# A decoder step's mixture of experts: experts, further blocks and combining in one block, weighted rows added by the gather

## Chip, cores and metric

One core of a Trainium2 chip runs the whole program. The metric is the device time of one execution in microseconds (us); the median of three runs is 2507.3 (2506.07 to 2510.52).

## What is computed

One layer of a decoder for 1024 prompt tokens and 32 sample tokens (8 sequences of 4), width 1024: a token mixer (gated delta rule beside windowed attention), then a mixture of experts. The change is in the second. Each token gets one of 4 groups, in it two of 8 experts of inner width 512, and one weight for each. Cut from the reference:

```
weights = p_group * top_p / jnp.sum(top_p, axis=-1, keepdims=True)
...
slot_tok = jnp.full((P,), N, jnp.int32).at[dest].set(flat_t[order])
slot_w = jnp.zeros((P,), h.dtype).at[dest].set(flat_w[order])
...
def expert_block(args):
    xblk, e = args
    return (jax.nn.silu(xblk @ w_gate[e]) * (xblk @ w_up[e])) @ w_down[e]
yb = lax.map(expert_block, (xb, block_e)).reshape(P, D)
y = jnp.zeros((N + 1, D), h.dtype).at[slot_tok].add(yb * slot_w[:, None])
...
x = x + gt2 * rmsnorm(f, g_ffn_post)
```

## The kernel before

Everything is float32. Large products split each operand into a high part (fp32r) and the rest, and take three products. The program is a row of blocks; at the end of a block all five engines meet at a barrier. The last five blocks are:

- `out_project` ends the token mixer, leaves the residual stream `c.x1` in SBUF, the normed rows `h2` in HBM (`h2_scratch`) and the router's logits.
- `route` (L2273) is one chain on VectorE (each `step` waits for the one before it, L2352). It finds both experts and weights (`c.weight`, 128 tokens by 9 tiles by 2), gives each (token, choice) pair a slot among 48 blocks of 128 (`c.slot`), and inverts that: `mine` tells for each pair and block whether the pair's slot is in the block (times the token's number, L2426), `lanes` tells the lane in it, and TensorE sums `lanes` by `mine` over 18 groups of pairs into `pids` (L2345), which becomes `c.ids`, the token of each slot. Meanwhile the weights of experts 0 and 1 are loaded.
- `experts` (L2456) runs 33 rounds: one block of 128 slots for each of the 32 experts and one further block. In a round GpSimd gathers 128 rows of `h2` by `c.ids`, TensorE transposes them and does the three products, ScalarE makes the high parts of the weights (L2611), VectorE the low parts (L2669), SyncE loads the next expert's 6 MB, and `store` (L2628) copies the result from PSUM to `ex_y` on ScalarE and issues its transfer to `expert_out_scratch` in HBM. ScalarE waits for the last two stores before the block ends (L2662).
- `overflow_experts` (L2716) takes whatever further blocks are left. Each engine reads their number from SBUF (L2738) and goes five times through a loop (L2739) whose body, three further blocks, stands behind a branch (L2740). SyncE first issues the loads of the output gate and of the last norm's gain (L2749, L2750). With these inputs no further block is left: the branch is taken past the body all five times, on all engines.
- `combine` (L2834), 9 tiles of 128 tokens (the last has 32). GpSimd gathers the first and the second expert's result rows of each token into `y1` and `y2` (L2872, four buffers of each), ScalarE multiplies `y1` by its weight (`first`, L2881), VectorE makes `f = y2 * weight + y1` (L2906), ScalarE takes the root of the mean square of `f` (`root`, L2886 to L2890), VectorE makes `o = f * rs * gate` (L2914) and adds `x1` (L2916), SyncE stores the tile (L2861). 

The order on each engine is written out by hand. In `combine` a tile's gathers wait only for the `f` of four tiles before (L2870); VectorE makes the `f` of a tile before the `o` of the one before.

Of the kernel before, what the change touches and what calls it, by code (L numbers as in the profile page):

```python
# [5 lines left out]
ACT = mybir.ActivationFunctionType  # L6
# [7 lines left out]
P = 128  # L14
# [2258 lines left out]
def route(nc, c, w_gate, w_up, w_down):  # L2273
# [4 lines left out]
    with ExitStack() as ctx:  # L2278
# [17 lines left out]
        mine = k.sb("rt_mine", [P, 2 * NT1, NBLK])  # L2296
        nb, at_lane = k.sb("rt_nb", [P, 2 * NT1]), k.sb("rt_at_lane", [P, 2 * NT1])
        lanes = k.sb("rt_lanes", [P, 2 * NT1, P])
        ppos, pcnt, pov, pids = k.psum("rt_pos_psum"), k.psum("rt_cnt_psum"), k.psum("rt_ov_psum"), k.psum("rt_ids_psum")
        made, vec, exped, ranked, counted, overs, placed = (k.sem("rt_" + n) for n in (  # L2300
            "made", "dve", "exped", "ranked", "counted", "overs", "placed"))
        bc = lambda ap, n: ap.unsqueeze(2).to_broadcast([P, NT1, n])
        MADE = 8
        with nc.Block() as block:
# [27 lines left out]
            def _(pe):  # L2332
# [8 lines left out]
                for m in range(2 * NT1):  # L2341
                    if m % NT1 == 0:
                        pe.wait_ge(vec, ROUTE_STEPS - 1 + m // NT1)
                    r = P if m // 2 < NT else NS
                    last = nc.tensor.matmul(pids[:, 0:NBLK], lanes[0:r, m, :], mine[0:r, m, :], start=(m == 0), stop=(m == 2 * NT1 - 1))  # L2345
                last.then_inc(placed, 1)

            @block.vector
            def _(dve):
# [76 lines left out]
                step(v.tensor_tensor(mine[:].rearrange("p (t n) b -> p t n b", n=2), mine[:].rearrange("p (t n) b -> p t n b", n=2),  # L2426
# [5 lines left out]
                assert steps[0] == ROUTE_STEPS, steps[0]  # L2432
                dve.wait_ge(placed, 1)
                step(v.tensor_copy(c.ids[:], pids[:, 0:NBLK]))

# [20 lines left out]
def experts(nc, c, w_gate, w_up, w_down):  # L2456


    with ExitStack() as ctx:
# [4 lines left out]
        wh = [k.sb(f"ex_wh{u}", [P, 4, FF], F32R) for u in range(HR)]  # L2464
        idx = [k.sb(f"ex_idx{b}", [P, 1], U32) for b in range(2)]
        seen = k.sb("ex_seen", [1, 1])
        x, y = ([k.sb(f"ex_{n}{b}", [P, D]) for b in range(2)] for n in ("x", "y"))
        xh, xl = (k.sb(f"ex_{n}", [P, D], F32R) for n in ("xh", "xl"))
        th, two, gu = (k.sb("ex_" + n, [P, FF]) for n in ("th", "two", "gu"))
        ah, al = (k.sb("ex_" + n, [P, FF], F32R) for n in ("ah", "al"))  # L2470
# [5 lines left out]
            "used", "w_high", "w_low", "idx", "turned", "x_high", "x_low", "tanhed", "two", "prod", "aturned", "a_high", "a_low", "y_copied"))  # L2476

# [26 lines left out]
        with nc.Block() as block:  # L2504
            @block.sync
            def _(sp):
# [23 lines left out]
                downs(NR - 2, 1, over)  # L2530

            @block.gpsimd
            def _(pool):
# [14 lines left out]
                gather(NR - 1, 0)  # L2548

            @block.tensor  # L2550
            def _(pe):
# [51 lines left out]
                downs(NR - 1, 0)  # L2603

            @block.scalar
            def _(act):
# [108 lines left out]

def overflow_experts(nc, c, g_post, w_gate, w_up, w_down):  # L2716


    with ExitStack() as ctx:
        k = Kit(nc, ctx)  # L2720
        wg, wu = k.sb("ov_wg", [P, KD, FF]), k.sb("ov_wu", [P, KD, FF])
        wd = k.sb("ov_wd", [P, FF // P, D])
        idx = k.sb("ov_idx", [P, 1], U32)
        seen = k.sb("ov_seen", [1, 1])
        x, xT, y = (k.sb("ov_" + n, [P, D]) for n in ("x", "xT", "y"))
        th, two, gu, actT = (k.sb("ov_" + n, [P, FF]) for n in ("th", "two", "gu", "actT"))
        TT = [k.psum(f"ov_T{b}") for b in range(2)]
        pg, pu, pa = k.psum("ov_gate"), k.psum("ov_up"), k.psum("ov_aT")
        pd = k.psum("ov_down", (P, D))
        w_loaded, x_loaded, stored, idxs, turned, t_act, t_dve, ups, tanhed, twos, prods, aturned, a_out, downed, y_act, y_dve = (k.sem("ov_" + n) for n in (  # L2730
            "w_loaded", "x_loaded", "stored", "idx", "turned", "t_act", "t_dve", "up", "tanhed", "two", "prod", "aturned", "a_out", "downed", "y_act", "y_dve"))

        GROUP = 3
        assert (NOV - 1) % GROUP == 0

        def blocks(eng, body, done=None):

            more = eng.value_load(c.over[0:1, NOV:NOV + 1], min_val=0, max_val=NOV - 1)  # L2738
            with eng.Fori(0, (NOV - 1) // GROUP) as i:  # L2739
                with eng.If(i * GROUP < more):  # L2740
                    for m in range(GROUP):
                        body(i * GROUP + m, eng.value_load(c.over[0:1, bass.ds(i * GROUP + (m + 1), 1)], min_val=0, max_val=NE - 1))
                    if done:
                        done(i)
        with nc.Block() as block:
            @block.sync
            def _(sp):
                at = slice(5 * D, 6 * D)
                sp.dma_start(c.gate[:, 0, :], c.mod[0:1, at].to_broadcast([P, D])).then_inc(c.gate_loaded, 16)  # L2749
                sp.dma_start(c.gpost[:], g_post[0:1, :].to_broadcast([P, D])).then_inc(c.gate_loaded, 16)  # L2750

                def body(n, e):
                    sp.wait_ge(downed, n)
# [334 lines left out]
```

## Time and profile before

| | us |
|---|---|
| median of 3 runs | 2507.3 |
| profiled execution, as the profiler has it (its span, first to last instruction) | 2501.4 |
| `experts`, from its first instruction to its last store's issue | 1821.4 to 2439.9 |
| `overflow_experts` | 2442.6 to 2453.0 |
| `combine` | 2453.0 to 2501.4 |

The profiler gives the profiled execution no time beside its span; the median of the runs is 5.9 us above that, and this difference holds what lies before the first and after the last instruction. Start times in rows are us from the span's start. A bracket at a row's end is the engine's idle time before the instruction and what ended it. PEld is TensorE's weight load; an engine's name with q is its sequencer (waits, branches, loads of registers, issues of transfers).

### The profile page before, as it was taken

Reading aid. Unit: us, or ns where it says so; the run is one execution under the profiler, and the core shown is the slowest. Engines: PE = TensorE matmul, PEld = TensorE weight load, DVE = VectorE, ACT = ScalarE, POOL = GpSimd, SP = SyncE. Lnnn points to the kernel's source line nnn. Section 1 sums busy time; section 2 is a strip of 40 time slices with the busy share of each in tenths; the row PEclk is TensorE's granted clock in tenths of the full one; section 3 lists DMA queues with packets and bytes.
Section 4 is the critical chain, followed back from the end, with each engine's and each line's share of the span. In section 5 each row is a group of like instructions: output and inputs, shape, how many; then the busy total and the mean of one; then the engine's idle time right before and its main releaser. Section 6 shows DMA issues by size and latency. Waiting matters only on the chain. (4 is left out here: it accounts for less than half of the span.)

```text
span 2501.4 us, 35761 instructions
## 1 busy us (share of the span) xinstructions
PE 2212.4 (88%) x13104; PEld 1942.0 (78%) x13105; DVE 1528.1 (61%) x2035; ACT 1143.0 (46%) x1623; POOL 378.2 (15%) x388
## 2 busy tenths in 40 slices
PE   6789999999997699999699999879489999999990
PEld 3578888988986598788599999868368888888870
DVE  3455675666566422566544444355669898989975
ACT  3343244344333311444434343233167777777764
POOL 1020220220221223223200000020021111111103
PEclk8899999999999876999899999989689999999995
DMA  9511121021021315400345555463569999999956
GB/s 382 169 46 39 32 71 52 20 70 52 24 66 27 98 39 153 150 18 4 118 139 149 149 147 152 117 204 110 202 248 406 404 403 401 409 399 406 405 195 236
DMA packets 310883, 432.17 MB, mean 173 GB/s; under 512 B 57698, under 2 KB 251730, under 8 KB 290755
## 3 DMA queue, kind: packets, MB, share of 16 engines
q1 hardware_dynamic: 289788, 369.53, 42.6%
q0 software_dynamic: 11296, 39.46, 4.2%
q10 hardware_dynamic: 9720, 22.11, 2.3%
q8 instruction: 51, 0.84, 0.1%
q14 instruction: 28, 0.23, 0.0%
HBM read 375.98 MB, written 57.10 MB: 173 GB/s over the span
## 5 line engine op out<-in xcount | busy, mean ns | idle before, releaser
L2669 DVE TENSOR_TENSOR ex_w_r<-ex_w,ex_wh 128x2048 fp32r<-128x2048 f32 x198 | 446.8, 2284 | 61.5 <-ACT ex_wh L2611 61.3
L2611 ACT ACTIVATE ex_wh<-ex_w 128x2048 fp32r<-128x2048 f32 x198 | 379.2, 1917 | 120.2 <-PE ex_up L2566 40.3
L2039 DVE TENSOR_TENSOR mg_w_r<-mg_w,mg_wh 128x1024 fp32r<-128x1024 f32 x94 | 115.0, 1225 | 134.4 <-ACT mg_wh L2001 134.3
L2001 ACT ACTIVATE mg_wh<-mg_w 128x1024 fp32r<-128x1024 f32 x94 | 99.6, 1059 | 174.3 <-DVE mg_out L2064 87.5
L908 PE MATMUL gd_ps<-hh,gd_wh 128*128 128x352 f32 x368 | 122.9, 334 | 10.7 <-ACT preS L628 10.7
L1988 PE MATMUL mg_psum<-hh,mg_wh 128*128 128x352 f32 x384 | 125.2, 326 | 1.7 <-PEq L1752 1.7
L1988 PE MATMUL mg_psum<-hh,mg_w_r 128*128 128x352 f32 x384 | 124.7, 325 | 0.0
L1988 PE MATMUL mg_psum<-hT_r,mg_wh 128*128 128x352 f32 x384 | 124.3, 324 | 0.0
L1988 PE MATMUL mg_psum<-mg_xh,mg_wh 128*128 128x352 f32 x384 | 124.0, 323 | 0.1
L1988 PE MATMUL mg_psum<-mg_xh,mg_w_r 128*128 128x352 f32 x384 | 123.6, 322 | 0.0
L908 PE MATMUL gd_ps<-hh,gd_w_r 128*128 128x352 f32 x368 | 118.3, 322 | 0.0
L908 PE MATMUL gd_ps<-hT_r,gd_wh 128*128 128x352 f32 x368 | 118.0, 321 | 0.0
L2537 POOL COPY ex_idx<-slot_tokens 128x1 uint32 (+1 forms) x33 | 39.0, 1183 | 498.3 <-PE ex_T L2556 461.1
L2566 PE MATMUL ex_gate<-ex_wh,ex_xh 128*128 128x512 f32 x264 | 108.1, 410 | 4.4 <-DVE ex_xl L2678 4.4
L2577 PE MATMUL ex_down<-ex_wh,ex_ah 128*128 128x512 f32 x264 | 108.0, 409 | 2.4 <-DVE ex_al L2682 2.4
L2566 PE MATMUL ex_gate<-ex_w_r,ex_xh 128*128 128x512 f32 x264 | 105.3, 399 | 0.0
L2566 PE MATMUL ex_gate<-ex_wh,ex_xl 128*128 128x512 f32 x264 | 105.3, 399 | 0.0
L2577 PE MATMUL ex_down<-ex_w_r,ex_ah 128*128 128x512 f32 x264 | 105.3, 399 | 0.0
L2577 PE MATMUL ex_down<-ex_wh,ex_al 128*128 128x512 f32 x264 | 105.2, 398 | 0.0
L767 DVE SCALAR_TENSOR_TENSOR gd_y<-gd_pre,gd_tw,gd_y 128x1024 f32<-128x1024 f32 x72 | 104.1, 1446 | 1.6
L2566 PE MATMUL ex_up<-ex_wh,ex_xl 128*128 128x512 f32 x264 | 104.8, 397 | 0.0
L2566 PE MATMUL ex_up<-ex_w_r,ex_xh 128*128 128x512 f32 x264 | 104.6, 396 | 0.0
(634 smaller groups left out, 5970.7 us busy)
## 6 DMA issues: line engine op xcount, KB each, us to landing
ex_w<-in_w_gate_dram SPq DMA_DIRECT2D x66, 1024.0 KB, 8.0
ex_w<-in_w_up_dram SPq DMA_DIRECT2D x66, 1024.0 KB, 7.5
ex_w<-in_w_down_dram SPq DMA_DIRECT2D x66, 1024.0 KB, 8.4
ada_w<-in_w_ada_dram SPq DMA_DIRECT2D x24, 1024.0 KB, 15.9
mg_w<-in_w_in_dram SPq DMA_DIRECT2D x48, 512.0 KB, 3.7
expert_out_scratch<-ex_y ACTq DMA_DIRECT2D x33, 512.0 KB, 7.7
gd_w<-in_w_in_dram SPq DMA_DIRECT2D x32, 512.0 KB, 4.5
mg_w<-in_w_br_gdn_dram SPq DMA_DIRECT2D x24, 512.0 KB, 3.7
```

The costliest lines, as they stand in the source:

```text
L767: nc.vector.scalar_tensor_tensor(y[t][:], pre[:, t, a:a + T], tw[:, t, a:a + 1], y[t][:], ALU.mult, ALU.add).then_inc(out, 1)
L908: last = nc.tensor.matmul(dst, a, b, start=(n == 0 and v == 0), stop=(n == KD - 1 and v == 2))
L1988: last = nc.tensor.matmul(pm[b][q][:, 0:R], a, x, start=(m == 0 and v == 0), stop=(m == KD - 1 and v == 2))
L2001: nc.scalar.activation(wh[q][:], wl[q][:], ACT.Copy).then_inc(w_high, 1)
L2039: nc.vector.tensor_tensor(wl_r[q][:], wl[q][:], wh[q][:].bitcast(F32), ALU.subtract).then_inc(w_low, 1)
L2537: nc.gpsimd.tensor_copy(idx[b][:], c.ids[:, bass.ds(e, 1)]).then_inc(idxs, 1)
L2566: last = nc.tensor.matmul(dst, a, w, start=(v == 0 and m == 0 and first == 0), stop=(v == 2 and m == 3 and first == 4))
L2577: last = nc.tensor.matmul(pd[:, n * FF:(n + 1) * FF], a, w[:, 2 * m + n, :], start=(half == 0 and m == 0 and v == 0), stop=(half == 1 and ...
L2611: nc.scalar.activation(wh[at][:], wl[b][u][:], ACT.Copy).then_inc(w_high, 1)
L2669: nc.vector.tensor_tensor(wl_r[b][u][:], wl[b][u][:], wh[at][:].bitcast(F32), ALU.subtract).then_inc(w_low, 1)
```

## The change

- `route` also computes the weight of each slot, `c.wslot` (128 lanes by 48 blocks): `mine` keeps its 0 and 1, the product with the token's number goes to a tile of its own in fp32r, and so does `lanes`; four VectorE steps split the weights into a high and a low part and multiply them into `mine_w`; 18 matmuls of 96 columns sum them, and two VectorE steps add the two halves. The 18 matmuls for the tokens now have fp32r operands.
- `store` multiplies the result by the slot's weight as it copies it, so that rows in `expert_out_scratch` are already weighted.
- `overflow_experts` and `combine` become parts of the block of `experts`, with tiles laid over the experts' weights (`late`). Engines meet no barrier between them. GpSimd waits for the last stores and for `v_done`, which ScalarE gives after its loop over further blocks, and gathers.
- In combining, the first rows are gathered straight into `f` (9 tiles, one for each token tile), and the second rows are gathered onto them with an addition in the transfer (`compute_op=ALU.add`), after the first's landing. `first` and the VectorE step that made `f` are gone.

```diff
 route:
+                pe.wait_ge(vec, ROUTE_STEPS + 4)
+                for m in range(2 * NT1):
+                    r = P if m // 2 < NT else NS
+                    last = nc.tensor.matmul(pws[:, 0:2 * NBLK], lanes[0:r, m, :], mine_w[0:r, m, :], start=(m == 0), stop=(m == 2 * NT1 - 1))
+                last.then_inc(weighed, 1)
...
+                step(v.tensor_copy(w_high[:], weights))
+                step(v.tensor_tensor(w_low[:], weights, w_high[:].bitcast(F32), ALU.subtract))
+                step(v.tensor_tensor(mine_w[:, :, 0:NBLK], mine[:], wide(w_high[:].bitcast(F32), NBLK), ALU.mult))
+                step(v.tensor_tensor(mine_w[:, :, NBLK:2 * NBLK], mine[:], wide(w_low[:].bitcast(F32), NBLK), ALU.mult))
                 dve.wait_ge(placed, 1)
                 step(v.tensor_copy(c.ids[:], pids[:, 0:NBLK]))
+                dve.wait_ge(weighed, 1)
+                step(v.tensor_copy(c.wslot[:], pws[:, 0:NBLK]))
+                step(v.tensor_tensor(c.wslot[:], c.wslot[:], pws[:, NBLK:2 * NBLK], ALU.add))
 experts, gpsimd:
+                blocks(pool, further(pool), further_block)
+                for b, n in LAST:
+                    pool.wait_ge(stored[b], n)
+                pool.wait_ge(v_done, 1)
...
+                def first(t):
+                    pool.indirect_dma_start(f[t][0:rows_of(t), :], None, c.yb[:], chosen(t, 0)).then_inc(first_in[t % WAYS], 16)
+                def second(t):
+                    pool.wait_ge(first_in[t % WAYS], times(t))
+                    pool.indirect_dma_start(f[t][0:rows_of(t), :], None, c.yb[:], chosen(t, 1), compute_op=ALU.add).then_inc(both_in[t % WAYS], 16)
+                for t in range(WAYS):
+                    first(t)
+                for t in range(N9):
+                    second(t)
+                    if t + WAYS < N9:
+                        first(t + WAYS)
 experts, scalar:
-                    nc.scalar.activation(y[b][:], pd[:], ACT.Copy).then_inc(copied, 1)
+                    nc.scalar.activation(y[b][:], pd[:], ACT.Copy, scale=c.wslot[:, bass.ds(e, 1)]).then_inc(copied, 1)
...
+                more = further(act)
                 store(NR - 1, 0, NE // 2, 6 * NR)
-                act.wait_ge(stored[0], 16 * (NE // 2 + 1))
-                act.wait_ge(stored[1], 16 * (NE // 2))
...
+                blocks(act, more, further_block, done)
+                nc.scalar.activation(vseal[:], c.bias[0:1, 0:1], ACT.Copy).then_inc(v_done, 1)
 combine, scalar and vector:
-                    nc.scalar.activation(y1[b][0:r, :], y1[b][0:r, :], ACT.Copy, scale=c.weight[0:r, t, 0:1]).then_inc(firsts, 1)
-                    nc.vector.scalar_tensor_tensor(f[t % 2][0:r, :], y2[b][0:r, :], c.weight[0:r, t, 1:2], y1[b][0:r, :], ALU.mult, ALU.add).then_inc(fs, 1)
-                    if t == NT - 1:
+                    if t == 2:
+                        dve.wait_ge(gate_s_loaded, 16 * NB)
```

GpSimd's instructions from the end of its loop over further blocks on. A name's first number is the buffer: before, `cb_y10` and `cb_y20` are the first and second rows of a tile (buffer 0), and `slot` their places. Before:

```order
L2739 COMPARE_AND_BRANCH
L2745 UNCONDITIONAL_BRANCH
L2865 UNCONDITIONAL_BRANCH
L2872 DMA cb_y10<-expert_out_scratch,slot 128x1024
L2872 DMA cb_y20<-expert_out_scratch,slot 128x1024
L2872 DMA cb_y11<-expert_out_scratch,slot 128x1024
L2872 DMA cb_y21<-expert_out_scratch,slot 128x1024
```

With the change (`cb_f0` is the tile that takes both rows; L2658 issues a first gather, L2662 a second, with the addition):

```order
L2524 COMPARE_AND_BRANCH
L2658 DMA cb_f0_11097<-expert_out_scratch,slot 128x1024
L2658 DMA cb_f1_11098<-expert_out_scratch,slot 128x1024
L2658 DMA cb_f2_11099<-expert_out_scratch,slot 128x1024
L2658 DMA cb_f3_11100<-expert_out_scratch,slot 128x1024
L2662 DMA cb_f0_11097<-expert_out_scratch,slot 128x1024
L2658 DMA cb_f4_11101<-expert_out_scratch,slot 128x1024
L2662 DMA cb_f1_11098<-expert_out_scratch,slot 128x1024
```

The two branches, at which the blocks' barriers stood, are gone. Four first gathers go ahead; from there a second gather, which waits for its first, and the next first gather take turns.

The end of `route` on VectorE. Before:

```order
L2424 TENSOR_SCALAR rt_nb<-rt_nb 128x18
L2425 TENSOR_TENSOR rt_at_lane<-rt_slotf,rt_nb 128x18
L2426 TENSOR_TENSOR rt_mine<-rt_mine,rt_tok 128x864
L2430 TENSOR_TENSOR rt_lanes<-rt_at_lane,rt_lane 128x1152 x2
L2434 CAST slot_tokens<-rt_ids_psum 128x48
```

With the change:

```order
L2435 TENSOR_TENSOR rt_mine_tokens<-rt_mine,rt_tok 128x864
L2439 TENSOR_TENSOR rt_lanes<-rt_at_lane,rt_lane 128x1152 x2
L2443 CAST rt_weight_high<-weight 128x18
L2444 TENSOR_TENSOR rt_weight_low<-weight,rt_weight_high 128x18
L2445 TENSOR_TENSOR rt_mine_weights<-rt_mine,rt_weight_high 128x18x48
L2446 TENSOR_TENSOR rt_mine_weights<-rt_mine,rt_weight_low 128x18x48
L2448 CAST slot_tokens<-rt_ids_psum 128x48
L2450 COPY slot_weights<-rt_weights_psum 128x48
L2451 TENSOR_TENSOR slot_weights<-slot_weights,rt_weights_psum 128x48
```

Four steps have come between `lanes` and the copy of the tokens, two behind it.

## Rows read from the trace of the kernel before

**Rows 1.** The page's first line.
```profile
span 2501.4 us, 35761 instructions
```
**Rows 2.** Stretches: us, each engine's busy us (instructions), PEclk, DMA share, GB/s.
```profile
1800.00:1821.00 21.00, 8.08 (x36) 7.83 (x36) 13.19 (x25) 0.00 (x0) 0.00 (x0) 0.50 0.73 298
...
1840.00:2420.00 580.00, 578.54 (x2674) 470.13 (x2673) 519.47 (x353) 456.75 (x352) 72.20 (x90) 1.00 0.98 390
...
2442.60:2453.00 10.40, 0.00 (x0) 0.00 (x0) 0.00 (x0) 0.19 (x1) 0.00 (x0) 0.51 0.26 105
...
2470.00:2480.00 10.00, 0.00 (x0) 0.00 (x0) 9.89 (x9) 7.88 (x15) 6.68 (x5) 0.50 1.01 395
2480.00:2501.40 21.40, 0.00 (x0) 0.00 (x0) 18.86 (x16) 9.99 (x20) 1.31 (x2) 0.50 0.51 198
```
**Rows 3.** Timeline from the last store to the first gathers.
```profile
2438.47 1.02 ACT L2631 ACTIVATE ex_y<-ex_down 128x1024 f32<-128x1024 f32 x1 [8.23 <-PE ex_down L2577]
2439.53 0.34 ACTq L2633 DMA_DIRECT2D expert_out_scratch<-ex_y  x1
2442.55 0.34 SPq L2749 DMA_DIRECT2D cb_gate<-mod_scratch  x1
...
2453.70 1.39 POOL L2872 DMA_INDIRECT cb_y<-expert_out_scratch,slot  x1 [81.82 <-PEq L2853]
2455.39 0.94 POOL L2872 DMA_INDIRECT cb_y<-expert_out_scratch,slot  x1 [0.31 <-issue]
```
**Rows 4.** Lines 2740 and 2745: count, ns min/median/max, first and last start.
```profile
L2740 ACTq COMPARE_BRANCH  x5: 50/50/50, 2443.5 to 2445.3; - x5
L2740 PEldq COMPARE_BRANCH  x5: 221/221/5658, 2443.7 to 2452.2; - x5
L2745 ACTq DRAIN  x1: 8/8/8, 2445.6 to 2445.6; - x1
L2745 POOLq DRAIN  x1: 46/46/46, 2446.7 to 2446.7; - x1
L2745 PEldq DRAIN  x1: 13/13/13, 2452.8 to 2452.8; - x1
```
**Rows 5.** Transfers of tile cb_y (the 18 gathers), issue to landing.
```profile
DMA to landing us min/median/max: 4.9/6.7/7.9
```
**Rows 6.** VectorE's timeline in combine: one tile in the middle, and the last.
```profile
2480.80 1.28 DVE L2906 SCALAR_TENSOR_TENSOR cb_f<-cb_y,weight 128x1024 f32<-128x1024 f32 x1
2482.00 1.28 DVE L2914 SCALAR_TENSOR_TENSOR cb_o<-cb_f,cb_rs,cb_gate 128x1024 f32<-128x1024 f32 x1
2483.31 1.22 DVE L2916 TENSOR_TENSOR cb_o<-cb_o,x 128x1024 f32<-128x1024 f32 x1
2484.45 1.28 DVE L2906 SCALAR_TENSOR_TENSOR cb_f<-cb_y,weight 128x1024 f32<-128x1024 f32 x1
...
2497.83 1.21 DVE L2916 TENSOR_TENSOR cb_o<-cb_o,x 32x1024 f32<-32x1024 f32 x1
```
**Rows 7.** ScalarE's timeline in combine: one product, and the root of the last tile.
```profile
2487.43 1.13 ACT L2881 ACTIVATE cb_y<-cb_y,weight 32x1024 f32<-32x1024 f32 x1
...
2493.05 1.06 ACT L2886 ACTIVATE cb_junk<-cb_f 32x1024 f32<-32x1024 f32 x1 [1.93 <-DVE cb_f L2906]
...
2494.56 0.20 ACT L2890 ACTIVATE cb_rs<-cb_lg 32x1 f32<-32x1 f32 x1
```
**Rows 8.** The end of route: VectorE, TensorE; then eight transposes in a round.
```profile
1809.93 1.06 DVE L2426 TENSOR_TENSOR rt_mine<-rt_mine,rt_tok 128x864 f32<-128x864 f32 x1
1811.02 2.75 DVE L2430 TENSOR_TENSOR rt_lanes<-rt_at_lane,rt_lane 128x1152 f32<-128x1152 f32 x2
1820.62 0.21 DVE L2434 CAST slot_tokens<-rt_ids_psum 128x48 uint32<-128x48 f32 x1 [6.85 <-PE rt_ids_psum L2345]
1812.44 8.08 PE L2345 MATMUL rt_ids_psum<-rt_mine,rt_lanes 128*128 128x48 f32 x36 [12.64 <-DVE rt_lanes L2430]
1844.35 1.04 PE L2556 MATMUL ex_T<-ident,ex_x 128*128 128x128 f32 x8
```

More of the change, by code:

```diff
@@ L2453, with experts @@
 UNITS = 6
-def experts(nc, c, w_gate, w_up, w_down):
+def experts(nc, c, g_post, w_gate, w_up, w_down, y_prompt, y_sample):
     with ExitStack() as ctx:
@@ L2464, in experts @@
         wh = [k.sb(f"ex_wh{u}", [P, 4, FF], F32R) for u in range(HR)]
+        xh, xl = (k.sb(f"ex_{n}", [P, D], F32R) for n in ("xh", "xl"))
+        th, two, gu = (k.sb("ex_" + n, [P, FF]) for n in ("th", "two", "gu"))
+        ah, al = (k.sb("ex_" + n, [P, FF], F32R) for n in ("ah", "al"))
+        c.late_end = nc.sbuf_base
         idx = [k.sb(f"ex_idx{b}", [P, 1], U32) for b in range(2)]
@@ L2476, in experts, with late @@
             "used", "w_high", "w_low", "idx", "turned", "x_high", "x_low", "tanhed", "two", "prod", "aturned", "a_high", "a_low", "y_copied"))
+        LAST = ((0, 16 * (NE // 2 + 1)), (1, 16 * (NE // 2)))
+        at = [c.late]
+        def late(name, shape, dt=F32):
+            where = at[0]
+            size = 4
+            for n in shape[1:]:
+                size *= n
+            at[0] += -(-size // 32) * 32
+            return nc.alloc_sbuf_tensor_at(name, shape, dt, offset=where)
+        wg, wu = late("ov_wg", [P, KD, FF]), late("ov_wu", [P, KD, FF])
@@ new lines, in experts, with further, blocks @@
+        GROUP = 3
+        assert (NOV - 1) % GROUP == 0
+        def further(eng):
+            return eng.value_load(c.over[0:1, NOV:NOV + 1], min_val=0, max_val=NOV - 1)
+        def blocks(eng, more, body, done=None):
+            with eng.Fori(0, (NOV - 1) // GROUP) as i:
+                with eng.If(i * GROUP < more):
+                    for m in range(GROUP):
+                        body(i * GROUP + m, eng.value_load(c.over[0:1, bass.ds(i * GROUP + (m + 1), 1)], min_val=0, max_val=NE - 1))
+                    if done:
+                        done(i)
@@ new lines, in experts @@
+        WAYS = 4
+        N9 = NT + 1
+        gate, gpost = late("cb_gate", [P, 2, D]), late("cb_gpost", [P, D])
+        f = [late(f"cb_f{t}", [P, D]) for t in range(N9)]
+        junk = late("cb_junk", [P, D])
+        o = [late(f"cb_o{b}", [P, D]) for b in range(WAYS)]
+        ss, lg, rs = (late("cb_" + n, [P, N9]) for n in ("ss", "lg", "rs"))
+        assert at[0] <= c.late_end, at[0]
+        ready, gate_loaded, gate_s_loaded = (k.sem("cb_" + n) for n in ("gate_ready", "gate_loaded", "gate_s_loaded"))
@@ L2478, in rounds, with times, rows_of @@
+        out_stored = [k.sem(f"cb_stored{b}") for b in range(WAYS)]
+        first_in, both_in = ([k.sem(f"cb_{n}{b}") for b in range(WAYS)] for n in ("first_in", "both_in"))
+        def times(t):
+            return 16 * (t // WAYS + 1)
+        squared, logged, rooted, scaled, outs_ = (k.sem("cb_" + n) for n in ("squared", "logged", "rooted", "scaled", "out"))
+        def rows_of(t):
+            return P if t < NT else NS
         def rounds(eng, body):
@@ L2665, in _ @@
+                for t in range(N9):
+                    root(t)
             @block.vector
@@ L2908, in out @@
+                blocks(dve, further(dve), further_block)
                 def out(t):
```

300 lines of the change are left out of this document (112 added, 188 removed).

## The prediction

> **What bounds the kernel now.** I read the page first, then a table of stretches, then the timeline of each engine around the block ends, then single tiles. The span is 2501.4 us [rows 1]; the runs' median is 5.9 us above it, and I add that difference unchanged at the end. In the experts' rounds TensorE is busy 578.54 of 580.00 us, VectorE 519 and ScalarE 457, at DMA share 0.98 and 390 GB/s [rows 2]: the rounds are bound by TensorE, with transfers close behind. After them comes a stretch in which nothing computes, 2442.6 to 2453.0: three columns of zeros [rows 2]. What ends it is the count of TensorE's branches: its first one past the body of a further block takes 5.658 us, its others 0.221, and its block ends at 2452.8, while ScalarE is done at 2445.6 and GpSimd at 2446.7 [rows 4]. So GpSimd, which has nothing to do with TensorE here, issues its first gather at 2453.70 [rows 3]. Combining takes 47.7 us from there. Transfers fill it first: DMA share 1.01 at 395 GB/s in 2470 to 2480, with VectorE at 9.89 of 10.00 us [rows 2]. From then on VectorE is the bound, with 3.65 us a tile (from one `f` at 2480.80 to the next at 2484.45) for three instructions [rows 6].
>
> **The change, part by part.** The last result leaves PSUM at 2438.47 and its transfer is issued by 2439.87; it had landed when the next block began, at 2442.55 [rows 3].
>
> Boundary. GpSimd's loop over further blocks now runs while it has nothing else to do (its last gather of `h2` lies some 80 us before its next work [rows 3]), and TensorE's loop holds up nobody until the end of the program, 50 us later. What GpSimd waits for is the last store's landing, at most 2442.5, and ScalarE's `v_done`. ScalarE goes through its loop behind the issue of the store (its first branch at 2443.5, its end at 2445.6, 2.2 us with the setting of the counter [rows 4]); its read of the count is moved ahead of the last copy, where it idles 8.23 us [rows 3]. That gives 2439.9 + 2.2 + 0.2 for the small instruction that sets `v_done`, 2442.3. The two meet. With 0.3 to 0.8 us until GpSimd issues (0.31 between gathers [rows 3]) the first gather goes out at 2443.0 instead of 2453.7: **-10.7**.
>
> Route. Before, VectorE waits 6.85 us for 36 passes of TensorE that take 8.08 [rows 8], 0.22 each. With fp32r operands there are 18 for the tokens, and they end before VectorE's four new steps do: two small ones and two of 864 elements at 1.06, with gaps 2.6 us, from 1813.8 to 1816.4. Then come 18 passes for the weights. Each costs at most what a pass of before costs, 0.22, and I bound it below by the transposes' 0.13 [rows 8]; then two VectorE steps of 0.2. From 1816.5 this ends at 1819.3 to 1821.1, against 1820.83: **-0.6**, between -1.5 and +0.3. The transposes of that row ran at the full clock (2.4 GHz, PEclk 1.00), route runs at 0.50 (1.2 GHz) [rows 2], so the upper end is the nearer one.
>
> Rounds. `store` reads a scale by a register: one more register instruction and at most the 0.1 us by which a copy with a weight (1.13) exceeds one without (1.02) [rows 7, 3]. ScalarE has 123 us of idle time in the 580 [rows 2] and TensorE 1.5, so 33 times 0.1 hides: **0**. If that cover were gone it would be +3.3.
>
> Combining, from the first gather to the end. Removed are `first` on ScalarE (9 times 1.13) and the `f` step on VectorE (9 times 1.28) [rows 7, 6]. VectorE falls from 3.65 to 2.45 us a tile, and is no longer the bound; the last gain, 1.2 us of gate product for the samples, moves ahead as well. What remains is the transfers and the tail behind the last gather. The bytes: 2 x 1056 rows of 4 KB are 8.65 MB of gathers, the output is 4.33 MB. Issue to landing of the quickest gather is 4.9 us [rows 5], of which 1.3 is its 0.52 MB, so 3.6 us is latency. Behind the last gather stand a root, 2493.05 to 2494.76, 1.7 us [rows 7]; two VectorE steps, 2.5; and the last store, from 2499.04 to 2501.4, 2.4 [rows 6, 1]: 6.6 us. Before the last gather lands, the outputs of six or seven tiles must also have gone, 3.15 to 3.4 MB, since a tile's output is issued some 4.4 us behind its gather. I take 400 GB/s, between the 395 with gathers in it and the round number above it.
>
> The unknown is what an addition costs. No transfer in the trace adds. **One pass** (as the 18 plain gathers): 3.6 + 11.8/0.4 + 6.6 = 39.7 us, -8.0. **Two passes**, because an added row is fetched twice, from HBM and from its destination, and written once: another 4.33 MB and half a tile of output, 3.6 + 16.4/0.4 + 6.6 = 51.2, +3.5. **Three passes**, if fetch, fetch and write go one behind the other: 21.2/0.4, 63.2 us, +15.5. Nothing excludes more. I take two, the middle: the engines' share of 1.01 says that they are full of movements one behind another, so that a second fetch isn't free, while the write overlaps with fetches already in the plain case. The sum is -10.7 - 0.6 + 3.5 = -7.8, a span of 2493.6 and a time of 2499.5; with one pass 2488.0, with three 2511.5.
>
> The Trainium skill speaks against this part of the change ("Collectives: The Full Stack", section "The bandwidth ceiling: the fold count and why AG ≠ RS ≠ AR"): an adding transfer puts two source reads for each chunk on the same ring, and so runs at about half the rate of a copying one, though the addition itself is free. By that rule the sum is that of two passes, 2499.5; by the row of plain gathers taken as it stands it would be 2488.0. No row of this trace can show which.
>
> The order on GpSimd's queue adds a wait: the second gather stands before the next first one, so a late landing holds both. In between lie three pairs of issues. If a landing takes the 7.9 us of the slowest row [rows 5], a tile takes 7.9/3 = 2.6 us by this path, against 3.9 us a tile of transfers with one pass and 5.2 with two. So it costs nothing while transfers are the bound. Issuing is no bound either: 2 x (0.94 + 0.31) = 2.5 us a tile [rows 3].
>
> **The rivals.** *The addition rides along (one pass).* For it: the destination is in SBUF, away from HBM. Then transfers allow about 3.9 us a tile and the time is 2488.0. Chance 0.24.
>
> *The addition costs between two and a half and three passes.* The gain at the boundary is nearly all given back: 2505 to 2512. Chance 0.10.
>
> *The addition isn't pipelined at all.* Here the result is slower. On each of the 16 engines a packet of the second gathers would wait for its destination row before it goes on, so that latency, not bytes, sets the pace. The balance tips to slower at 2.7 passes (each pass beyond two costs 12 us), and by over 0.2% at 3.1. At four passes the time is 2523. Against it: GpSimd's plain gathers overlap well. Chance 0.14.
>
> *The boundary isn't won, or the rounds lengthen.* ScalarE's or GpSimd's first branch past the larger body could take what TensorE's takes, 5.7 us [rows 4]; before, ScalarE had 3 us of waiting ahead of its branch, now it has none. With two passes that gives 2505. Against it: 50 ns in the row of before, for a body of much the same length. Chance 0.07; the same goes for rounds lengthened by `store`, 2503, which only a TensorE with more idle time would show.
>
> **How the numbers follow.** The forecast, two passes (1.5 to 2.5: 2494 to 2505), has 0.45. A measurement of this kernel can tell about 0.2% from no change, that is 5 us: faster means below 2502.3, slower above 2512.3. Faster gets the case of one pass (0.24), 0.38 of the forecast's 0.45, and 0.03 of the boundary case, where it meets one pass: 0.65. Slower gets the unpipelined case and 0.01 of the boundary's: 0.15. The rest is the same: 0.20. The range goes from just below the case of one pass with the lower bound of route, 2487, to a little over three passes, 2513.
>
> **What would show it.** Right: the first gather at about 2443 on the old clock; no idle block of 10 us; a `further` loop of ScalarE of about 2.2 us behind the last store; DMA share near 1 in combining until about 12 us before the end; ScalarE waiting for gathers before each root, and VectorE for roots; second gathers with more packets, or longer ones, than first gathers. The table of stretches for combining then gives the number of passes. Wrong: VectorE still full in combining (one pass and a faster queue than I think), a GpSimd queue that waits for landings while the DMA share is low (the chain of first and second gather is the bound), adding packets of three times a plain one's time, or rounds whose TensorE is idle more than 1.5 us.

## The result, and the profile after

The changed kernel takes 2486.1 us (median of 4 runs, 2484.69 to 2488.74) against 2507.4 for the kernel before (median of 4, 2506.07 to 2510.52): a ratio of 0.9908, with a 95% interval of 0.9887 to 0.993. Forecast were 2499.5 us, between 2487 and 2513. It is faster, as forecast, but by 21.4 us and not by 7.8, and lies 0.9 us below the range.

The page's first line, then the table of stretches (us, each engine's busy us with its instructions, PEclk, DMA share, GB/s):

```profile
span 2483.2 us, 35750 instructions
```
```profile
1845.00:2420.00 575.00, 571.48 (x2708) 474.80 (x2707) 526.85 (x356) 460.63 (x355) 86.59 (x90) 1.00 0.97 394
2427.30:2431.00 3.70, 0.00 (x0) 0.00 (x0) 0.00 (x0) 1.21 (x4) 0.00 (x0) 0.87 0.37 146
2431.00:2441.00 10.00, 0.00 (x0) 0.00 (x0) 1.23 (x1) 0.51 (x1) 6.51 (x7) 0.50 0.96 324
2441.00:2451.00 10.00, 0.00 (x0) 0.00 (x0) 2.51 (x2) 3.27 (x8) 8.17 (x7) 0.50 1.03 251
...
2461.00:2471.00 10.00, 0.00 (x0) 0.00 (x0) 5.73 (x6) 3.36 (x9) 3.00 (x2) 0.50 1.06 266
2471.00:2483.20 12.20, 0.00 (x0) 0.00 (x0) 8.17 (x7) 4.75 (x12) 0.00 (x0) 0.50 0.64 215
```

The same first stretch of the kernel before:

```profile
1845.00:2420.00 575.00, 573.54 (x2650) 466.05 (x2649) 516.55 (x351) 453.62 (x350) 72.20 (x90) 1.00 0.98 390
```

Two things stand in these rows. The dead stretch [rows 2] is gone: 3.7 us lie between the last copy and the first gather. And in the rounds, at the same clock (1.00, the level of 2.4 GHz) and with TensorE nearly as full as before (571.5 against 573.5 us), 575 us hold 2708 matmuls and not 2650. Nothing in the prediction speaks of that.

The span's difference of 18.2 us, by events that both traces have (start of the one to start of the other, where nothing else is said):

| | before | after | difference | forecast |
|---|---|---|---|---|
| start to `route` (code not changed) | 1783.2 | 1787.1 | +3.9 | |
| `route` to the first transposes | 43.1 | 43.6 | +0.5 | -0.6 |
| first transposes to the last `ex_down` | 611.7 | 595.1 | -16.6 | 0 |
| last `ex_y` in SBUF to the first gather | 14.2 | 3.7 | -10.5 | -10.7 |
| first gather to the end | 47.7 | 52.1 | +4.4 | +3.5 |

The first line is no effect of the change: over the runs below, code that nobody touched ends anywhere from 1783 to 1798. So times of single executions are compared by the stretches behind it. The profiled execution of after took 1.7 us more than its span; the 5.9 us that the prediction added were therefore mostly the distance of a quick execution to the median.

The boundary, timeline of after:

```profile
2426.22 1.11 ACT L2778 ACTIVATE ex_y<-ex_down,slot_weights 128x1024 f32<-128x1024 f32 x1 [6.55 <-PE ex_down L2697]
2427.36 0.34 ACTq L2780 DMA_DIRECT2D expert_out_scratch<-ex_y  x1
...
2430.00 0.20 ACT L2830 ACTIVATE ov_seal<-bias 1x1 f32<-1x1 f32 x1 [2.06 <-issue]
2430.04 0.34 SPq L2606 DMA_DIRECT2D cb_gate<-mod_scratch  x1
...
2431.05 0.94 POOL L2658 DMA_INDIRECT cb_f<-expert_out_scratch,slot  x1 [67.75 <-ACT ov_seal L2830]
```

This answers to [rows 3]. SyncE, which waits for the last store alone, goes on at 2430.04, and ScalarE's loop ends in the same moment, `ov_seal` at 2430.00: the two meet, as the prediction had it. GpSimd goes on 0.85 us after the end of `ov_seal` (2430.20). TensorE's loop runs until 2435.5 and nobody waits for it.

Combining: the first gathers (L2658), the second ones (L2662) and the landings of both (tile `cb_f`: ns min/median/max, first and last start), and queue 0 (packets, MB, share of 16 engines) from the first gather to the last tile, after and then before:

```profile
L2658 POOL DMA_INDIRECT cb_f<-expert_out_scratch,slot x9: 936/962/1688, 2431.0 to 2452.7; - x9
L2662 POOL DMA_INDIRECT cb_f<-expert_out_scratch,slot x9: 1355/1550/2216, 2437.6 to 2465.1; - x9
DMA to landing us min/median/max: 6.3/9.1/14.4
```
```profile
q0 software_dynamic: 2400, 8.65, 72.1%
```
```profile
q0 software_dynamic: 2400, 8.65, 53.0%
```

72.1% of 47.3 us are 34.1 us of all 16 engines, 53.0% of 44.1 are 23.4: the same rows cost 10.7 us more. Packet by packet, 1024 of the 1056 adding ones took 327 ns within 5, the plain ones 159 in the median, a ratio of 2.06. That is two passes. DMA share is 0.96 in the first 10 us and then 1.03 to 1.06 until 2471, VectorE is down to 5.7 us of 10: transfers are the bound.

### The profile page after: what moved, and what is told of

Read it like the earlier page. It is cut to its first block and busy times, and to the rows that moved or that the text cites. A ratio compares the mean times of both kernels' runs of the same rounds, so it can differ in the third digit from the quotient of the medians.

```text
span 2483.2 us, 35750 instructions
## 1 busy us (share of the span) xinstructions
PE 2198.5 (89%) x13104; PEld 1940.3 (78%) x13105; DVE 1520.5 (61%) x2032; ACT 1133.7 (46%) x1615; POOL 400.3 (16%) x388
## 5 line engine op out<-in xcount | busy, mean ns | idle before, releaser
L908 PE MATMUL gd_ps<-hh,gd_wh 128*128 128x352 f32 x368 | 123.0, 334 | 10.7 <-ACT preS L628 10.7
L2629 POOL COPY ex_idx<-slot_tokens 128x1 uint32 (+1 forms) x33 | 54.4, 1650 | 468.5 <-PE ex_T L2676 430.8
L2686 PE MATMUL ex_up<-ex_wh,ex_xh 128*128 128x512 f32 x264 | 102.8, 389 | 0.0
```

The source lines that it names most:

```text
L908: last = nc.tensor.matmul(dst, a, b, start=(n == 0 and v == 0), stop=(n == KD - 1 and v == 2))
L2629: nc.gpsimd.tensor_copy(idx[b][:], c.ids[:, bass.ds(e, 1)]).then_inc(idxs, 1)
L2686: last = nc.tensor.matmul(dst, a, w, start=(v == 0 and m == 0 and first == 0), stop=(v == 2 and m == 3 and first == 4))
```

## The experiments

The theory for the rounds was formed at once: the change reorders the tiles of `experts` in SBUF (the list that begins with `ex_wh`, L2464 before, L2481 after), so that `ex_xh` to `ex_al` stand at another distance from the weights. "Distance" is the start of `ex_xh` to `ex_al` in a partition less that of the weights' tiles `ex_w` and `ex_wh`, modulo 256 bytes. From the start of the first `ex_w` to that of `ex_xh` lie 16 tiles of 8192 bytes and, before, also three small tiles of 32 bytes and four of 4096: 147552 bytes, which is 96 modulo 256. After, the 16 tiles alone lie between, and the distance is 0. The other tiles of both groups are 2048, 4096 or 8192 bytes long, so that one distance holds for all.

**The order of tiles, alone and undone.**

```diff
 e1_before_tile_order, in the kernel before (e2_after_tiles_back: the reverse in the changed one):
         wh = [k.sb(f"ex_wh{u}", [P, 4, FF], F32R) for u in range(HR)]
+        xh, xl = ...; th, two, gu = ...; ah, al = ...
         idx, seen, x, y = ...
-        xh, xl = ...; th, two, gu = ...; ah, al = ...
```

> The kernel before, with one edit: in SBUF the tiles ex_xh, ex_xl, ex_th, ex_two, ex_gu, ex_ah and ex_al stand ahead of ex_idx, ex_seen, ex_x and ex_y, as the change has them, instead of behind. Theory, place in SBUF: the rounds of the changed kernel are shorter (17.72 us against 18.18, a 128x512 matmul every 227 ns against 234) because the stationary operands (xh, xl, ah, al) now stand at another distance from the moving ones; then this edit alone brings a round period near 17.7 us and a time near 2507 - 14 = 2493 us. Rival, the work in a round (the store's scale, no barrier behind the loop, other code): the period stays at 18.18 us and the time within 3 us of 2507.

> The changed kernel with its tiles put back into the order of before (idx, seen, x, y, then xh to al; cb_f0 to cb_f8 lie at the start of the region over the weights, so that nothing of it reaches the moved tiles). Place in SBUF: the round period goes back to 18.18 us and the time to about 2486 + 14 = 2500 us. Rival, the work in a round or what the profile happened to catch: the period stays at 17.72 us and the time within 3 us of 2486.

Measured: 2495.5 us against 2509.1, ratio 0.9945 (0.9927 to 0.9964), for the order alone; 2505.5, ratio 0.9988 (0.9973 to 1.0003), for the change without it. The copies of the result, 33 in each trace (ns min/median/max, then the starts of the first and the last), for before, after, e1 and e2:

```profile
L2631 ACT ACTIVATE ex_y<-ex_down x33: 1024/1028/1032, 1865.5 to 2438.5; 128x1024 f32<-128x1024 f32 x33
```
```profile
L2778 ACT ACTIVATE ex_y<-ex_down,slot_weights x33: 1113/1117/1122, 1869.2 to 2426.2; 128x1024 f32<-128x1024 f32 x33
```
```profile
L2631 ACT ACTIVATE ex_y<-ex_down x33: 1024/1031/1032, 1873.1 to 2431.1; 128x1024 f32<-128x1024 f32 x33
```
```profile
L2778 ACT ACTIVATE ex_y<-ex_down,slot_weights x33: 1114/1121/1124, 1868.2 to 2441.2; 128x1024 f32<-128x1024 f32 x33
```

From first to last copy: 573.0, 557.0, 558.0, 573.0 us. The order alone brings 15 us, and undoing it takes all back. The sixteenth microsecond is none of the change's either: between the last two copies lie 8.7 us in after, where the granted clock of the last round was 1.00, and 10.3 before (0.82), 10.2 in e1 (0.83) and 10.1 in e18, the changed kernel once more (0.81), which has 558.4 us in all. Away from the ends the copies come every 18.18 us before and in e2, every 17.72 in after, every 17.70 in e1. So the store's scale, the missing barrier and the rest of the change brought the rounds nothing. Without the order, the whole change is no faster than the kernel before by what its runs can tell.

**Distance or order?** Eight runs of the kernel before with bytes left free ahead of a tile (`k.sb("ex_pad", [P, n])`): in the new order ahead of `ex_xh` (e5: 32, e10: 256, e13: 64, e14: 192 bytes), in the old order ahead of `ex_xh` (e6: 32, e9: 416), ahead of `ex_ah` only (e7: 32), and ahead of `ex_xh` and again of `ex_th` (e8: 32 each).

> The kernel before with the tiles in the order of the change, and 32 bytes left free ahead of ex_xh: ex_xh to ex_al start at multiples of 64 bytes again, as they did before, while the weights' tiles start 32 bytes past one. Theory, alignment to 64 bytes of the tiles xh to al against the weights' tiles: the matmul goes back to 234 ns and the round to 18.18 us. Rival, order (how far the tiles stand from each other, or which of them VectorE, ScalarE and transfers write beside): the round stays at 17.70 us.

> The kernel before in its own order, with 32 bytes left free between ex_y1 and ex_xh: ex_xh to ex_al start 32 bytes past a multiple of 64, as the weights' tiles do, nothing else moves. Alignment: matmul 227 ns, round 17.70 us, time about 13 us below the kernel before. Order: 234 ns and 18.18 us as before.

> The kernel before with the 32 bytes left free ahead of ex_ah only: ex_ah and ex_al, the stationary operands of the second product, move by 32 bytes. If it is the stationary operand's own start that counts: matmuls into ex_down take 227 ns, those into ex_gate and ex_up stay at 234 ns, round about 18.03 us. If it is what runs beside (VectorE's and ScalarE's reads and writes of th, two, gu): no change, 234 ns everywhere. If one tile does for all: 227 ns everywhere.

> The kernel before with 32 bytes left free ahead of ex_xh and 32 more ahead of ex_th: only ex_xh and ex_xl, the stationary operands of the first two products, start 32 bytes past a multiple of 64. If it is the stationary operand's own start that counts: matmuls into ex_gate and ex_up 227 ns, those into ex_down 234 ns, round about 17.87 us. Rivals as in the run with ex_ah and ex_al.

> The kernel before in its own order, with 416 bytes left free between ex_y1 and ex_xh: ex_xh to ex_al now start at the same place modulo 512 bytes as the weights' tiles (160), 17.4 KB further on than in the order of the change. So far the fast round (17.70 us) went with starts that are alike to 512 bytes and more (in the order of the change they are alike to 8192), and every other start gave 18.07 to 18.18. If alike modulo 512 is enough: 227 ns and 17.70 us, about 14 us less than before. If more than that counts, or the order: 18.05 to 18.2 us.

> The kernel before with the tiles in the order of the change and 256 bytes left free ahead of ex_xh: starts of ex_xh to ex_al and of the weights' tiles are alike modulo 256 and not 512. If 256 is the period: 227 ns, 17.70 us. If not: 18.05 to 18.2 us as in the other shifted runs.

> The kernel before with the tiles in the order of the change and 64 bytes left free ahead of ex_xh, so that ex_xh to ex_al start 64 bytes past the weights' tiles modulo 256. Only a distance of 0 is fast: 231 to 235 ns, round 18.05 to 18.2 us. Any multiple of 64 but not 128 is fast, or the cost grows with the distance: 227 to 229 ns.

> As the run with 64 bytes, with 192: ex_xh to ex_al start 192 bytes past the weights' tiles modulo 256, the distance that slot_weights' 192 bytes would give if they stood between the two. Only 0 is fast: 18.05 to 18.2 us. Otherwise 227 to 229 ns; a place faster than 0 would show as less than 226.

The same row of e9, e10, e14, e5:

```profile
L2632 ACT ACTIVATE ex_y<-ex_down x33: 1024/1031/1032, 1878.0 to 2436.0; 128x1024 f32<-128x1024 f32 x33
```
```profile
L2632 ACT ACTIVATE ex_y<-ex_down x33: 1023/1028/1032, 1867.5 to 2425.5; 128x1024 f32<-128x1024 f32 x33
```
```profile
L2632 ACT ACTIVATE ex_y<-ex_down x33: 1024/1027/1032, 1868.3 to 2429.5; 128x1024 f32<-128x1024 f32 x33
```
```profile
L2632 ACT ACTIVATE ex_y<-ex_down x33: 1024/1027/1031, 1876.5 to 2447.1; 128x1024 f32<-128x1024 f32 x33
```

All runs by distance; the pace is the mean time from the start of one 128x512 matmul of `ex_up` to the next:

| distance mod 256 | runs | first to last copy, us | pace, ns | round, us |
|---|---|---|---|---|
| 0 | after, e1, e9, e10 | 557.0, 558.0, 558.0, 558.0 | 226.7 | 17.70 to 17.72 |
| 32 | e5 | 570.6 | 233.3 | 18.11 |
| 64 | e13 | 570.8 | 233.3 | 18.11 |
| 96 | before, e2 | 573.0, 573.0 | 234.2 | 18.18 |
| 128 | e6 | 568.3 | 233.2 | 18.08 |
| 192 | e14 | 561.2 | 228.9 | 17.81 |

(The last round of e6 took 8.7 us and not some 10, as that of after did, so its 568.3 is about 1.5 us low beside the others; the column of rounds is free of this. Another way of averaging moves a pace by up to 0.2 ns.)

So it is the distance: e9 keeps the old order and is fast, e5 and e13 have the new one and are slow. Nor is it the place of `ex_xh` by itself: `slot_weights`, 192 bytes that only the changed kernel has, moves all tiles on by 192, so that `ex_xh` starts at the same byte in e14 as in after, at 228.9 ns against 226.7, while before and e2, 192 bytes apart at one distance, have the same pace. e9 and e10 show that 256 bytes are enough of a period, and e6 that 128 are not. That any multiple of 64 but 128 is fast fell with e13, and alignment to 64 bytes with e6. e7 shows that a stationary operand acts on its own matmuls: with only `ex_ah` and `ex_al` moved by 32 (from distance 96 to 128) those of `ex_down` come every 232.2 ns and those of `ex_up` stay at 234.2. With `ex_xh` and `ex_xl` at 128 (e8) those of `ex_up` come every 232.4; `ex_ah` and `ex_al` moved as well there, by 64 to distance 160, and `ex_down` has 233.5, so e8 tells less than it was meant to. The size was wrong in both, since 128 was expected to be a fast place: rounds of 18.12 and 18.07 us against 18.03 and 17.87. And at this one distance `ex_up` has 233.2 ns in e6 and 232.4 in e8, so something else counts for up to 1 ns. The times of these runs against the kernel before (0.9955, 0.9931, 0.9934 for e9, e10, e14; 0.9991, 0.9986, 0.9996 for e5, e13, e7; 0.9975 and 0.9967 for e6 and e8) go the same way; their intervals are 0.002 wide on either side.

One more thing shows it in the trace. Matmuls of `ex_up` in before, twelve in a row, the first and the last; then in after:

```profile
1999.77 0.40 PE L2566 MATMUL ex_up<-ex_wh,ex_xl 128*128 128x512 f32 x1
...
2002.35 0.40 PE L2566 MATMUL ex_up<-ex_w_r,ex_xh 128*128 128x512 f32 x1
```
```profile
1999.80 0.39 PE L2686 MATMUL ex_up<-ex_w_r,ex_xh 128*128 128x512 f32 x1
...
2002.29 0.39 PE L2686 MATMUL ex_up<-ex_wh,ex_xh 128*128 128x512 f32 x1
```

2.58 us against 2.49 for eleven steps. In after every step is 225 to 228 ns (226 or 227 in e1); in before the steps run through a cycle of seven (231, 234, 235, 233, 232, 238, 237), at distance 32 one of two (232, 235), at 192 one of three (226, 229, 232), each within 1 ns. Why the distance matters, and in such cycles, stays open: no run was made on the cause.

**The boundary alone.**

```diff
 e11_no_further_blocks, in the kernel before:
-        overflow_experts(nc, c, g_ffn_post, w_gate, w_up, w_down)
 combine, sync:
+                sp.dma_start(gate[:, 0, :], ...).then_inc(c.gate_loaded, 16)
+                sp.dma_start(gpost[:], ...).then_inc(c.gate_loaded, 16)
```

> The kernel before without the block of further blocks (leaves out the further blocks' computation, of which these inputs have none; the loads of gate and gain are issued at the start of combining). This is the boundary alone: one barrier stays, the loops, the branch past TensorE's body and one barrier go. Theory, the 14.2 us from the last ex_y to the first gather were loops and code loading: 14.2 falls to about 4.5 us, rounds stay at 18.18 us, and combining takes 1 to 4 us longer, since the gate's 1 MB now moves beside the first gathers: about 2507 - 9.7 + 2.5 = 2500 us. Rival, the barriers and the last store's landing make most of it: 14.2 falls to 10 or more, 2505 us.

Measured: 2499.7 us against 2507.2, ratio 0.997 (0.9956 to 0.9984). Last `ex_y` to first gather 3.74 us, combining 49.0 against 47.7, rounds as before. Its timeline:

```profile
2444.17 0.34 ACTq L2633 DMA_DIRECT2D expert_out_scratch<-ex_y  x1
2447.19 0.34 SPq L2856 DMA_DIRECT2D cb_gate<-mod_scratch  x1
...
2447.88 0.94 POOL L2874 DMA_INDIRECT cb_y<-expert_out_scratch,slot  x1 [71.35 <-PEq L2853]
```

3.74 here, with a barrier left, and 3.72 in the change, with none. The two are near each other by two small differences that cancel: from the store's issue to SyncE's next one it is 3.02 us here and in before, with the barrier, and 2.68 in after, without; from there to the first gather it is 0.69 here and 1.01 in after, where GpSimd also waits for `v_done`. So a barrier at which the other engines stand already costs some 0.3 us at most. The 10.5 us were the loops, TensorE's branch and the second meeting behind them, which e11 takes away together. The change gains them by hiding its loops, not by dropping barriers.

**The price of the addition.**

```diff
 e3_after_no_addition, in the changed kernel:
-  pool.indirect_dma_start(f[t]..., chosen(t, 1), compute_op=ALU.add)
+  pool.indirect_dma_start(f[t]..., chosen(t, 1))
 e4_after_vector_adds:
-  pool.wait_ge(first_in[t % WAYS], times(t))
-  pool.indirect_dma_start(f[t]..., chosen(t, 1), compute_op=ALU.add)
+  pool.indirect_dma_start(y2[t]..., chosen(t, 1))
 vector:
+  nc.vector.tensor_tensor(f[t]..., f[t]..., y2[t]..., ALU.add).then_inc(summed, 1)
```

In e4 a tile's two gathers also go one behind the other, and from the fifth tile on they wait for the addition of four tiles before.

> The changed kernel without the addition in the second gather: the second rows overwrite the first ones, all else is as it was (leaves out the sum of the two experts' rows). Two passes for an adding packet (327 ns for 4096 bytes against 160): the 2112 adding rows cost 2112 x 167 ns / 16 engines, twice over for 16384 descriptors being 4 KB each, that is, by the sum of the prediction, about 12 us, so that combining takes 40 us and the time is near 2474 us. Rival, the wait for a first gather and the issue on GpSimd bound combining and not the packets: less than 4 us gained, 2482 us or more.

> The changed kernel with the addition moved out of the transfer: the second rows of a tile are gathered plainly into a tile of their own (laid over the region of the further blocks' weights), with no wait for the first's landing, and VectorE adds them (one 128x1024 step a tile, no multiplication, since the rows come weighted). Two passes for an adding packet: combining loses the second pass, about 40 to 43 us from first gather to end, and the time is near 2476 us, 8 to 12 below the changed kernel. Rival, the combining is bound by the waits of its chain (landing, root, two VectorE steps) and not by the packets: within 3 us of 2486, or above it for the added step, 9 x 1.2 us.

Queue 0 in e3, from 2434.6 to 2471.5:

```profile
q0 software_dynamic: 2400, 8.65, 62.1%
```

62.1% of 36.9 us are 22.9 us, about the 23.4 of the kernel before. e3 takes 42.1 us for combining and 2478.0 in all (ratio 0.9884, 0.9854 to 0.9914): the addition costs 10 us (11 against the repetition e18), and not the 12 that were expected. The expectation counted 2112 adding rows where 1056 add; 1056 times 168 ns on 16 engines are 11.1 us. And VectorE then shows: its last tiles come every 2.45 us, which is its two steps. e4 takes 48.3 us, 2483.7 in all (0.9856 to 0.9915): only 4 us of those 10 came back. Its rival was half right. VectorE goes at 3.59 us a tile without a gap from its second addition on, and starts late. The loads of gate and gain are issued just ahead of the first gathers, and both are late: their product ends 10.1 us after the first gather's issue, and the first tile's rows have landed 0.25 us later still:

```profile
2436.26 0.63 SPq L2608 DMA_DIRECT2D cb_gpost<-in_g_ffn_post_dram  x1
2436.88 0.94 POOL L2659 DMA_INDIRECT cb_f<-expert_out_scratch,slot  x1 [69.08 <-ACT ov_seal L2829]
...
2445.77 1.23 DVE L2920 TENSOR_TENSOR cb_gate<-cb_gate,cb_gpost 128x1024 f32<-128x1024 f32 x1 [20.88 <-DMA cb_gpost<-in_g_ffn_post_dram]
2447.24 1.22 DVE L2908 TENSOR_TENSOR cb_f<-cb_f,cb_y 128x1024 f32<-128x1024 f32 x1 [0.25 <-DMA cb_y<-expert_out_scratch,slot]
```

**Sharing the addition.** e12 lets odd tiles add in the transfer and even ones on VectorE; e16 only tiles 2, 4 and 6; e15 none. All three issue the gate's loads early:

```diff
 experts, sync:
-                for b, n in LAST:
-                    sp.wait_ge(stored[b], n)
+                sp.wait_ge(used, before(NR - 1, 6))
                 sp.dma_start(gate[:, 0, :], ...).then_inc(gate_loaded, 16)
                 sp.dma_start(gpost[:], ...).then_inc(gate_loaded, 16)
+                for b, n in LAST:
+                    sp.wait_ge(stored[b], n)
```

> The changed kernel with two edits: the loads of gate and gain are issued once the last round has begun its last product (they need only the odd buffers of the weights), and the additions are shared: even tiles gather their second rows plainly into a tile of their own and VectorE adds them, odd tiles keep the addition in the transfer. In combining, the DMA engines' packets are 34 us of 52 with all additions in the transfer (23 without any), and VectorE's steps 33 us with all on it (3.6 us a tile). Shared, the packets take 28.5 us and VectorE 9 x 2.45 + 5 x 1.14 = 27.8 us: combining about 44 us against 52.1, the gate's 1 MB out of its way, and the time 2476 us. Rival, the start of combining (first landing, up to 12 us) bounds it whatever is shared: 2482 us or more.

> The changed kernel with all additions on VectorE (as in the run with VectorE's addition, 48.3 us of combining) and the loads of gate and gain issued once the last round's first products and the one before it are done, instead of behind the last stores. If those loads stood ahead of the first rows (first tile's rows in 10.4 us after the first gather's issue, against 6.3 for a gather before), the first addition starts near 8 us and combining takes 8 + 9 x 3.6 + 4.5 = 45 us. If only VectorE's own pace and the tail count and the first landing stays at 10 us: 48 us.

> As the run before, with tiles 2, 4 and 6 adding in the transfer again (their second gather is issued behind the gathers of the next tile): VectorE saves 3 x 1.14 us, the packets take 4 us of the 16 engines more (27 of 45 us for the gathers, 11 for the stores). VectorE the bound: combining 42 us. The queue the bound, as with half of the tiles: a second gather with the addition waits for its first behind other rows and holds up the queue, 46 us or more.

Combining took 50.1 us in e12, 45.7 in e15, 54.3 in e16; the times are 2488.1, 2478.4 and 2489.9. Both shared kernels are slower than e15, which shares nothing. The waits of e16 (us in total, times, longest), and then its combining up to 5 us before the end:

```profile
DVE cb_f L2925 <- DMA cb_y<-expert_out_scratch,slot: 16.0, 3, 12.8
...
POOL cb_f L2673 <- DMA cb_f<-expert_out_scratch,slot: 12.1, 3, 4.7
```
```profile
2438.70:2488.00 49.30, 0.00 (x0) 0.00 (x0) 27.63 (x23) 14.96 (x37) 23.93 (x18) 0.50 0.79 253
```

VectorE is busy for 27.6 of these 49.3 us, and DMA share is 0.79: neither is full. GpSimd stands before each adding gather until its first rows have landed (12.1 us in three waits), with the next tiles' gathers behind it. In the changed kernel four first gathers are ahead, and it waits 6.4 us in three. For e16 the order on GpSimd, which I made with less lead, is therefore the likely cause. For e12 it is less clear: its adding gathers wait 6.4 us in three too, as many as in the changed kernel, its DMA share is 0.83, and VectorE stands for 11.3 us in four waits for roots, whose rows come with the adding gathers. Shared additions with four first gathers ahead were not tried, so these two runs say nothing against sharing as such.

**The better version, beside the change.** e17 is e15 with the samples' gate also loaded and multiplied early.

> The run with all additions on VectorE and the early gate, and the sample rows' gate also loaded and multiplied ahead of the first addition instead of in front of the third tile. VectorE the bound from the first landing on: 1.1 us less, combining 44.5 us, and 6 to 8 us below the changed kernel in the same job. Rival, the landings bound the later tiles: no less than 45.7 us.

> The changed kernel as it is, once more, for a comparison on one chip: combining 52 us, rounds of 17.72 us, the last ex_y to the first gather 3.7 us, and a ratio to the kernel before near 0.991.

On one chip, in one job: e17 2479.0 us, ratio 0.9889 (0.9867 to 0.991); e18, the change once more, 2488.0, ratio 0.9928 (0.9904 to 0.9952). Combining 44.2 us against 53.4. VectorE in e17:

```profile
2436.26 1.22 DVE L2925 TENSOR_TENSOR cb_f<-cb_f,cb_y 128x1024 f32<-128x1024 f32 x1 [10.50 <-DMA cb_y<-expert_out_scratch,slot]
2439.25 1.23 DVE L2925 TENSOR_TENSOR cb_f<-cb_f,cb_y 128x1024 f32<-128x1024 f32 x1 [1.77 <-DMA cb_y<-expert_out_scratch,slot]
2440.40 1.28 DVE L2933 SCALAR_TENSOR_TENSOR cb_o<-cb_f,cb_rs,cb_gate 128x1024 f32<-128x1024 f32 x1
2441.71 1.22 DVE L2935 TENSOR_TENSOR cb_o<-cb_o,x 128x1024 f32<-128x1024 f32 x1
2442.85 1.24 DVE L2925 TENSOR_TENSOR cb_f<-cb_f,cb_y 128x1024 f32<-128x1024 f32 x1
```

It keeps the change's boundary and placement, and gives the addition back to VectorE, which starts 7.0 us behind the first gather (10.4 in e4) and from the second addition on has one gap, of 0.40 us. Without the addition in the transfer, and with the gate's loads out of the way, the change is 9 us faster.

## Why the prediction was wrong

- **Rounds, the step that failed.** "Rounds ... 0" went through the instructions that the change adds to a round and found them hidden; that held (the copy takes 1.12 us and not 1.03, and a round 17.72 us with the scale against 17.70 without it, in e1). What it never listed is that the change reorders tiles in SBUF, which takes a 128x512 matmul from 234.2 to 226.7 ns. So the term was -15 us and not 0, 15 of the 21 us. The diff showed the moved lines, and the trace of before held a hint, matmuls of one shape at seven different intervals; I read neither as a term.
- **Boundary: right**, -10.5 against -10.7. The chain was as written, down to the meeting of store and `v_done` (SyncE goes on at 2430.04, `ov_seal` runs from 2430.00 to 2430.20). The rival of a branch that loads on ScalarE did not happen.
- **Combining: right in mechanism and nearly in size.** Two passes were forecast at 51.2 us; 52.1 were measured in the profile of the result and 53.4 in its repetition. e2, with the same instructions issued in the same order, took 57.0: its gate product, which waits for the loads of gate and gain, starts 9.8 us after the first gather's issue against 4.6 in after, and the first gather lands after 10.3 us against 6.6 (rows below). Why both were late there isn't shown. That the gate's 1 MB, before hidden in the dead stretch, now moves beside the first gathers was no term of the sum; e11 prices it at 1.3 us, e15 against e4 at 2.7, each from one pair of traces.
- **The packets.** The half rate of an adding transfer ("Collectives: The Full Stack", section "The bandwidth ceiling: the fold count and why AG ≠ RS ≠ AR", of the Trainium skill) is what the packets show, 327 ns against 159.
- **Route: wrong by a little**, +0.5 in every pair against -0.6, above the upper bound of +0.3. VectorE waits 3.96 us for the 18 passes of the weights. Their start came as forecast, right behind VectorE's four new steps (1820.24) and the tokens' passes, but they come every 0.22 us (0.225; the tokens' 0.222, the fp32 ones of before 0.219), and the 18 take 4.24 us from first to last. So the transposes' 0.13 was no guide, and even the upper bound, 18 times 0.22 and two steps, was too low by 0.2 us.
- **The range.** Its lower end was the case of one pass. No case had a gain in the rounds. Had the tiles kept their order, the change would have given 2505.5 (e2), within the range.

```profile
1816.29 4.15 PE L2349 MATMUL rt_ids_psum<-rt_mine_tokens,rt_lanes 128*128 128x48 f32 x18 [12.63 <-DVE rt_lanes L2439]
1820.38 4.24 PE L2354 MATMUL rt_weights_psum<-rt_mine_weights,rt_lanes 128*128 128x96 f32 x18
1824.72 0.21 DVE L2450 COPY slot_weights<-rt_weights_psum 128x48 f32<-128x48 f32 x1 [3.96 <-PE rt_weights_psum L2354]
```

(The end of `route` in after, timeline of TensorE and VectorE; it answers to [rows 8].)

```profile
2455.86 1.23 DVE L2916 TENSOR_TENSOR cb_gate<-cb_gate,cb_gpost 128x1024 f32<-128x1024 f32 x1 [22.17 <-DMA cb_gpost<-in_g_ffn_post_dram]
2456.30 2.25 POOL L2662 DMA_INDIRECT cb_f<-expert_out_scratch,slot  x1 [5.61 <-DMA cb_f<-expert_out_scratch,slot]
```

(e2, whose first gather is issued at 2446.03: the gate product, and the first second gather, which waits for the first landing.)

## What to carry to other kernels

A diff that reorders allocations is a change of its own, and belongs in the sum: if TensorE bounds a stretch, compare the start-to-start time of equal matmuls before and after, and try to start the stationary operands' tiles at the same place modulo 256 bytes as the moving ones'. Moving an elementwise addition into a transfer pays only where transfers have room: here it freed VectorE and filled the DMA engines, which were the next bound. When work is hidden by taking a dead stretch away, ask what else was hidden in that stretch; here it was the gate's loads.

## What was not expected of the hardware

- The pace of a 128x512 matmul, at a granted clock of 1.00 all the time, went from 226.7 to 234.2 ns with the distance of its operands' tiles in SBUF alone; 0 modulo 256 was the fastest of the distances tried.
- An adding packet of 4 KB takes 327 ns against 159, a little over the double, and a gather that adds keeps GpSimd 1.55 us for its issue against 0.96.
- TensorE's passes over 96 columns came every 0.225 us and those over 48 every 0.222, at the level of 1.2 GHz.
- A barrier at which the other engines have already arrived cost some 0.3 us at most (3.02 us from the store's issue to SyncE's next with it, 2.68 without).
